# Final norm of an MoE step: GpSimd weighs blocks 0 and 2, VectorE scales them

## The diff under test

In the ending GpSimd gets a part, `weigh_rows`: it waits for the norm's weight, then for the addition to block 0, and multiplies the block's rows by the weight into `yout`; then the same for block 2. VectorE's scaling of these two blocks becomes one of `yout` in place by the reciprocal alone, behind a new wait on `weighed`. Block 1 stays as it was. The five `alone` semaphores become one, and GpSimd gets a `close_round`, which only a second round runs.

```
--- before.py
+++ after.py
@@ -248,9 +248,9 @@
         posShift, finDone, normed = sem("pos_shift"), sem("fin_done"), sem("normed")
         finScale, fnwIn, ptLastOut = sem("fin_scale"), sem("fnw_in"), sem("pt_last_out")
         yHigh, yRest, yMid, yLow = sem("y_high"), sem("y_rest"), sem("y_mid"), sem("y_low")
-        aloneP, aloneV, aloneT, aloneA, aloneS = sem("alone_pool"), sem("alone_dve"), sem("alone_pe"), sem("alone_act"), sem("alone_sp")
+        alone = sem("alone")
         warm = sem("warm")
-        busyOut = sem("busy_out")
+        busyOut, weighed = sem("busy_out"), sem("weighed")
         identIn, foldOut, foldMM, finFoldMM, earlyP = sem("ident_in"), sem("fold_out"), sem("fold_mm"), sem("fin_fold_mm"), sem("early_p")
         rwOut = sem("rw_out")
         lgPartMM, lgPartOut = sem("lg_part_mm"), sem("lg_part_out")
@@ -424,7 +424,7 @@
                 sp.wait_ge(wUsed, r * (LPE * E) + 4 * (MATS - NG_) + START)
                 load_matrix(MATS - 1, E - 1, 2)
                 sp.wait_ge(wUsed, r * (LPE * E) + 4 * NEXT + START)
-                sp.sem_inc(aloneS, 1)
+                sp.sem_inc(alone, 1)
 
             yp = A["y_prompt"][0].rearrange("(b p) d -> b p d", p=128)
             def outputs():
@@ -466,8 +466,13 @@
                              u[:, :, NP + 2:].rearrange("p c (s w) -> p c s w", w=10)[:, :, :, 8:10]).then_inc(tailIn, 1)
 
 
+            def close_round(r):
+
+                pool.wait_ge(accDone, (r + 1) * (3 * E) + START)
+                pool.sem_inc(alone, 1)
+
             def pick(value, par):
-                pool.sem_inc(aloneP, 1)
+                pool.sem_inc(alone, 1)
                 pool.tensor_copy(eh[:, par, :], expCol[:, value].broadcast_to([128, SLOTS])).then_inc(ehDone, 1)
 
             pool.wait_ge(tailIn, 1)
@@ -482,9 +487,16 @@
                         pool.wait_ge(wUsed, r * (LPE * E) + (it * (LPE * PER_LOOP) + used_after(I_GATE, j - 1)) + START)
                         pick(bass.ds(it * PER_LOOP + (j + 1), 1), buf(j + 1))
 
+            def weigh_rows():
+
+                pool.wait_ge(fnwIn, 48)
+                for b in (0, 2):
+                    pool.wait_ge(accDone, 3 * (E - 1) + b + 1 + START)
+                    pool.tensor_tensor(yout[:, b, 0:WIDE[b]], xb[b], fnw[b], ALU.mult).then_inc(weighed, 1)
+
             one_round(0)
             pool.wait_ge(roundsDone, 1)
-            further_rounds(pool, one_round)
+            further_rounds(pool, one_round, close_round, ending=weigh_rows)
 
 
         @block.scalar
@@ -719,7 +731,7 @@
             def close_round(r):
 
                 act.wait_ge(accDone, (r + 1) * (3 * E) + START)
-                act.sem_inc(aloneA, 1)
+                act.sem_inc(alone, 1)
 
             one_round(0)
             act.wait_ge(roundsDone, 1)
@@ -1085,7 +1097,7 @@
 
                 if not isinstance(r, int):
                     dve.wait_ge(prep, r * (E + 1) + START)
-                    dve.sem_inc(aloneV, 1)
+                    dve.sem_inc(alone, 1)
                     TS(posm[:], posm[:], -float(SLOTS), None, ALU.add).then_inc(posShift, 1)
                 dve.wait_ge(posShift, r + START)
                 if not isinstance(r, int):
@@ -1163,7 +1175,11 @@
                     dve.wait_ge(finRoot, b + 1)
                     dve.reciprocal(st[:, 6 + b:7 + b], st[:, 3 + b:4 + b]).then_inc(finScale, 1)
                     dve.wait_ge(finScale, b + 1)
-                    STT(yout[:, b, 0:WIDE[b]], xb[b], st[:, 6 + b:7 + b], fnw[b], ALU.mult, ALU.mult).then_inc(finDone, 1)
+                    if b == 1:
+                        STT(yout[:, b, :], xb[b], st[:, 6 + b:7 + b], fnw[b], ALU.mult, ALU.mult).then_inc(finDone, 1)
+                    else:
+                        dve.wait_ge(weighed, b // 2 + 1)
+                        TS(yout[:, b, 0:WIDE[b]], yout[:, b, 0:WIDE[b]], st[:, 6 + b:7 + b], None, ALU.mult).then_inc(finDone, 1)
 
             further_rounds(dve, one_round, rounds=rounds[0], ending=scales)
 
@@ -1659,7 +1675,7 @@
                 pe.wait_ge(yRest, e0 + E + START)
                 pe.wait_ge(accDone, (e0 + E) * 3 + START)
                 pe.wait_ge(gtOut, e0 + E + START)
-                pe.sem_inc(aloneT, 1)
+                pe.sem_inc(alone, 1)
 
             def fold_final():
```

## The computation

```
def rmsnorm(x, w):
    y = x * lax.rsqrt(jnp.mean(x * x, axis=-1, keepdims=True) + EPS)
    return y * w
...
x = x + mix
x = x + moe(rmsnorm(x, norm_ffn_w), router_w, ..., w_down, b_down)
...
y_prompt = rmsnorm(xp, final_norm_w)
y_sample = rmsnorm(xs, final_norm_w)
```

## Where the time went without the edit

| | |
|---|---|
| median of 3 runs | 1118.62 us (1117.61 to 1119.2) |
| the profiled execution | 1117.7 us |
| its span, first to last instruction | 1115.9 us |
| TensorE busy | 1081.5 us (97%) |
| VectorE, ScalarE, GpSimd busy | 392.4, 161.3, 18.2 us |
| last expert's first addition to the last scaling's end | 1104.27 to 1111.44 us |

### Its profile

One profiled execution on the slowest core, in us unless ns is written; L12 is line 12 of the kernel. 1 busy time (PEld: TensorE's weight loads), 2 busy tenths in 40 slices (PEclk: granted clock), 3 DMA queues, 4 the chain that ended last, 5 costly groups with the idle time before them and its releaser, 6 DMA issues.

```text
span 1115.9 us, 15393 instructions
## 1 busy us (share of the span) xinstructions
PE 1081.5 (97%) x6267; PEld 458.1 (41%) x6267; DVE 392.4 (35%) x703; ACT 161.3 (14%) x282; POOL 18.2 (2%) x45
## 2 busy tenths in 40 slices
PE   8999999999999999999999999999999999999996
PEld 5656764433333333333333333333333333333322
DVE  4165384513333333333333332333222333333324
ACT  3101124311111111111111111111111011111102
POOL 0002000000000000000000000000000000000000
PEclk9999999999999999999999999999999999999998
DMA  9970339999999999999999999999999999999995
GB/s 324 333 236 16 136 134 377 381 420 432 423 431 431 432 432 432 432 432 432 432 432 432 431 431 432 432 432 432 432 431 432 432 431 431 431 425 427 429 424 218
DMA packets 42888, 432.44 MB, mean 388 GB/s; under 512 B 3983, under 2 KB 23235, under 8 KB 26853
## 3 DMA queue, kind: packets, MB, share of 16 engines
q1 hardware_dynamic: 41968, 431.03, 92.7%
q10 hardware_dynamic: 885, 0.95, 0.3%
HBM read 428.26 MB, written 3.71 MB: 387 GB/s over the span
## 4 chain that ended last, share of the span: by engine, by line
PE 71%; DMA 26%; DVE 1%; issue 0%; ACT 0%; SPq 0%; ACTq 0%; DVEq 0%
PE ps L1581 42%; DMA ring<-in_w_gate 18%; PE ps L1240 9%; PE ps L1549 4%; DMA ring<-in_w_down 4%; DMA ring<-in_w_up 4%; PE ps L1359 3%; PE ps L1461 2%; PE ps L1559 2%; PE ps L1533 1%; PE ps L1230 1%; PE ps L1464 1%; PE ps L1615 1%; PE ps L1524 0%; DMA x<-in_x_prompt 0%
## 5 line engine op out<-in xcount | busy, mean ns | idle before, releaser
L1581 PE MATMUL ps<-ring,RT 128*64 128x512 f32 x2080 | 459.8, 593 | 16.2 <-DMA ring<-in_w_gate 15.1
L1581 PEld LDWEIGHTS ps<-ring,RT 128*64 128x64 f32 x2080 | 149.3, 137 | 297.1 <-issue 278.3
L1581 PE MATMUL ps<-ring,R 128*64 128x512 f32 x992 | 218.3, 592 | 1.1 <-DMA ring<-in_w_down 1.1
L1581 PEld LDWEIGHTS ps<-ring,R 128*64 128x64 f32 x992 | 69.6, 137 | 128.7 <-issue 126.3
L1075 DVE SCALAR_TENSOR_TENSOR x<-ps,R,x 128x1024 f32<-128x1024 f32 (+1 forms) x96 | 106.0, 1104 | 12.0 <-PE ps L1652 3.4
L1240 PE MATMUL ps<-R,ring 128*128 128x320 f32 x384 | 107.5, 436 | 0.4 <-issue 0.4
L1081 DVE TENSOR_TENSOR RT<-ps,R 128x512 f32<-128x512 f32 x31 | 21.4, 692 | 245.5 <-ACT R L662 245.5
L1240 PEld LDWEIGHTS ps<-R,ring 128*128 128x128 f32 x384 | 71.8, 190 | 31.3 <-issue 1.8
L1549 PE MATMUL ps<-R 64*128 64x512 bf16 x558 | 69.3, 380 | 0.0
L1131 DVE TENSOR_SCALAR RT<-ps 128x512 f32<-128x512 f32 x32 | 22.1, 692 | 125.9 <-PE ps L1581 125.9
L1123 DVE TENSOR_SCALAR RT<-ps 128x512 f32<-128x512 f32 x32 | 22.1, 692 | 121.4 <-PE ps L1581 121.4
(11 more groups left out here) (240 smaller groups left out, 599.8 us busy)
## 6 DMA issues: line engine op xcount, KB each, us to landing
ring<-in_w_gate SPq DMA_DIRECT2D x26, 4096.0 KB, 36.2
ring<-in_w_up SPq DMA_DIRECT2D x25, 4096.0 KB, 34.1
ring<-in_w_down SPq DMA_DIRECT2D x24, 4096.0 KB, 37.6
ring<-in_w_down SPq DMA_DIRECT2D x12, 2048.0 KB, 40.2
ring<-in_w_up SPq DMA_DIRECT2D x12, 2048.0 KB, 39.3
ring<-in_w_gate SPq DMA_DIRECT2D x10, 2048.0 KB, 40.4
ring<-in_w_in SPq DMA_DIRECT2D x14, 1024.0 KB, 13.0
ring<-in_w_down SPq DMA_DIRECT2D x8, 1024.0 KB, 37.8
```

Source lines behind the costliest of these rows:

```text
L1581: ins = MM(shape(ps[64 * half:64 * half + 64, to, :]), lhs(k), cols(w, half), start=False, stop=(k == KT - 1))
```

## Expected

TensorE's weight stream bounds the kernel, VectorE its ending: 0.80 us saved, 0.82 paid by the block, 0.04 by waits, +0.06 at the last issue. Taken as +0.2 us, this gave 1118.8 us, range 1116.9 to 1120.4.

## Timing with the edit

About level: a run takes 0.15% more time than it did.

The changed kernel takes 1119.85 us (median of 20 runs, 1118.19 to 1120.65), the kernel before 1118.3 us (20 runs, 1116.34 to 1119.31). The ratio is 1.0015, with a 95% interval of 1.0008 to 1.0021: slower by 1.5 us, less than the 0.2% set as the bound of no change. Timed once more beside other kernels (10 runs against 27) it stood at 1.0008 (0.9999 to 1.0017), so the size of the loss is less sure than the first interval says. The forecast was 1118.8 us, in a range of 1116.9 to 1120.4: the sign and the range held, and of the 1.5 us only 0.2 were foreseen (the forecast stood on a median before of 1118.62, from three runs).

What follows compares the result with a forecast made beforehand.

Steps and rivals of the forecast that it cites:

- The bound and the place: Whole kernel: TensorE bounds it, 97% busy; the change acts only on the last 12 us, a VectorE chain.
- The two cheaper scalings: VectorE's scalings of blocks 0 and 2: 1285 and 750 ns become 754 and 481, 0.80 us off the chain.
- The block, which cancels the saving: Block 0's scaling on VectorE waits for GpSimd's product of block 2, ending at 1109.50 instead of 1109.19: 0.82 us paid.
- The size of GpSimd's terms: GpSimd's products: 1.90 us (block 0, hidden behind additions) and 1.04 us (block 2), starting 0.06 us after the addition.
- The landings: Outputs' DMAs at the end: two large outputs leave 0.31 us later; +0.2 us taken at the end.
- No block: Ending: the new TENSOR_SCALAR isn't held by GpSimd, last scaling ends 0.7 us earlier, 1117.9 us; chance 0.22.
- Additions blocked too: Ending: GpSimd's block 0 product also holds VectorE's additions from PSUM, +1.8 us, 1120.4 us; chance 0.08.
- VectorE first: Ending: block 0's scaling starts before block 2's product, block 1's scaling is blocked instead, 1118.7 us; chance 0.15.
- The late GpSimd: Ending: GpSimd's first product comes after 1107.9 by its code or start; 0.5 us gives 1119.0 to 1119.3; chance 0.10.

Runs made afterwards that it cites:

- experiment 1: The changed kernel without the weighing (one semaphore and `close_round` kept, scalings as before): 1118.46 us against 1118.33 for the kernel before, ratio 1.0002.
- experiment 2: The changed kernel with GpSimd weighing block 0 only, block 2 scaled with its weight on VectorE as before: 1118.52 us against 1118.33 before, ratio 1.0001.
- experiment 3: The changed kernel with GpSimd weighing block 2 only, block 0 scaled with its weight on VectorE as before: 1119.35 us, one execution.
- experiment 4: The changed kernel with GpSimd starting block 2's product only after VectorE has scaled block 0: 1117.85 us, one execution.
- experiment 5: The changed kernel, GpSimd repeating both products after the last scaling, plus one with a spread second input: products of 2.34, 1.26 and 1.90 us.
- experiment 6: The kernel before with block 0's output held back until block 1 is scaled: 1120.68 us against 1118.68, ratio 1.0017.
- experiment 8: The kernel before, outputs at the changed kernel's times by a VectorE copy, block 2 scaled without weight: 1118.95 us against 1118.25, ratio 1.0007.
- experiment 7: The kernel before without the outputs of blocks 0 and 1: one execution, span closing 10.7 us after the last expert's first addition.
- experiment 10: The changed kernel with GpSimd weighing block 0 only, scaled and sent out in two halves: 1117.77 us against 1118.25 before, ratio 0.9996.

## Afterwards

### Why the prediction was right, and where it was off

**The bound and the place: right.** Nothing ahead of the additions moved, the ending is VectorE's chain, and one semaphore for five changes nothing (experiment 1).

**The two cheaper scalings: right.** They take 0.75 us (experiment 2) and 485 ns, for the 754 and 481 of the earlier trace rows.

**The block, which cancels the saving: right in kind.** The new TENSOR_SCALAR is held by a product, as its doubled rate suggested. In the prediction's rule a blocked instruction ends at GpSimd's end plus its own time less 0.15. Here block 0's scaling ended at +5.58, which is 5.03 + 0.75 less 0.20, and the scalings of experiments 3 and 4 give 0.20 as well.

**The size of GpSimd's terms: off.** The prediction took 1.90 and 1.04 us from L456 and L460, whose second inputs are spread columns; two full inputs take 2.37 and 1.26 (experiment 5). And GpSimd started 0.15 us behind the addition (1105.66 + 1.28 = 1106.94 to 1107.10, by rounded rows), not 0.06 as from L844 to L464. So block 0's product ended at +3.80, not +3.24, and was not hidden: VectorE sat idle for 0.31 us and started the scaling 0.27 later than before; the prediction's upper bound of 2.1 us for the product was too low as well. Block 2's product no longer started when its block was added, but behind the first. It ended at +5.03 instead of +4.63, and with it block 0's scaling at +5.58 instead of +5.23. The last issue came 0.40 us later than before, against the 0.06 forecast. With the measured lengths and starts put in, the prediction's own sum gives this chain within 0.06 us, so its steps were right and two sizes were wrong.

**The landings: off by most of the rest.** The prediction gave them +0.2 us at the end, bounded by the shift of the first output. The first output shifted by 0.66, but the endings close 1.1 to 1.2 us later on average over three profiles (0.7 to 1.7). Experiments 6 and 8 show that later outputs alone, with nothing on GpSimd, move the end by 0.8 to 1.5. The trace's DMA records split the shift of the changed kernel. ScalarE's output writes its last data packet at +11.12, +11.14 and +11.23, where the kernel before has +10.76 and experiment 1 +10.41: on average 0.6 us later. The rest of the 1.1 is the lag from there to the landing, on average 1.2 us where it was 0.6, with no output's data moving any more. So the data end about as much later as they are issued, and a longer lag behind them adds as much again. These are averages of three profiles and two, each scattering by 0.1 to 1 us. What makes the lag longer isn't settled, but without GpSimd it is 1.1 us too (experiment 8), and in experiment 5 it was 1.6 behind a last packet at +10.80. Experiment 7 leaves 1.0 of 4.0 us of the last landing to the other outputs, and experiments 2 and 10 moved the first issue 0.3 and 0.5 us forward and gained nothing at the close. The scatter of one kernel's close is 0.9 us.

**The rivals.** No block: excluded by experiment 2 against the changed kernel. Additions blocked too: excluded, 3.53 us for the three beside a product. VectorE first: the prediction hung it on a margin of 0.07 us in the starts. Experiments 3 and 4 show, on scalings of two SBUF tensors, that VectorE can start 0.05 us earlier and still be blocked; so its 0.15 looks too high, though no run has this TENSOR_SCALAR start first. The late GpSimd, given 0.10 and 1119.0 to 1119.3 us, came true in part: the first product was late by 0.16 us against VectorE's readiness at +3.64, though through its length and start and not through its code. One reading was a little off too: block 2's root was ready 0.6 us ahead of VectorE's reciprocal (1109.89 to 1110.50), not 0.7, which changes nothing in the sum.

**The whole.** Of the 1.5 us between the medians (0.9 to 2.4 by the interval; 0.9 us, -0.1 to 1.9, in the second timing), 0.4 lies in the chain up to the last issue, seen within 0.02 us in three profiles; the rest lies behind it, where the profiles show 0.3 to 1.3 more. That 1119.85 lies in the range is in part luck: the range reached to 1120.4 for additions that would be blocked, which they weren't, and every other case ended at 1119.3 or below.

### What to carry to other kernels

The product that GpSimd took over cost VectorE nothing while VectorE's instructions read PSUM and one SBUF tensor. A product that met a scaling of two SBUF tensors, or a TENSOR_SCALAR at the doubled rate, added most of its own length to it (0.92 to 1.11 us for 1.26), so such work should fit into VectorE's PSUM phase or stay undone. When a duration is taken from another line's row, look in the kernel whether its operands are spread or full: the shapes in the row are the same. At the end of a kernel look at the issue times of all outputs, the first one's too, and not only at the last computation.

### What was not expected of the hardware

VectorE's record can start 0.03 to 0.05 us before GpSimd's and VectorE still be the one blocked (2.39 and 2.38 us for 1.28). A spread second input made a GpSimd product 0.44 us cheaper at 1024 columns (1.90 against 2.34). SyncE's DMA issues took 0.34 us for 512 KB and 0.52 for 128 KB in the kernel before, but up to 1.37 us in experiments 4, 6 and 10, where other outputs were issued at other times ahead of them; what in that makes them long wasn't tried. And the last landing came 0.4 to 1.7 us behind the last packet of data.
